# Seven state steps with two slots of four panel triples, and the right-hand sides copied earlier

### Which function is being tuned?

```python
p = jnp.einsum('btd,de->bte', xn, w_in)
gB, gC, hA = jnp.split(p[..., :3 * CONV_DIM], 3, axis=-1)
y_a = gC * _causal_dwconv(gB * hA, conv_a_w)
...
def step(S, inp):
    r_t, w_t, k_t, v_t, kk_t, a_t = inp
    sa = jnp.einsum('bhvk,bhk->bhv', S, -kk_t)
    S = (S * w_t[:, :, None, :] + sa[..., None] * (kk_t * a_t)[:, :, None, :]
         + v_t[..., None] * k_t[:, :, None, :])
    return S, jnp.einsum('bhvk,bhk->bhv', S, r_t)
...
y_b = _head_group_norm(y, lnx_w, lnx_b)
bonus = jnp.sum(r4 * k4 * r_k.astype(jnp.float32), axis=-1, keepdims=True) * v4
y_b = (y_b + bonus.reshape(b, t, RWKV_DIM)).astype(xn.dtype) * g
return jnp.einsum('bte,ed->btd', jnp.concatenate([y_a, y_b], axis=-1), w_out)
```

### What was edited?

Each of the state steps 0 to 6 had three slots of fill: slot 0 between `state_rhs` (with `values` or `scores_23`) and `state_sa`, slot 1 between `state_sa` and `state_out`, slot 2 between `state_out` and the next `state_rhs`, with 2, 3 and 3 triples (2, 2 and 3 in step 6). Now slot 0 is gone, and slots 1 and 2 hold 4 triples each. One triple of the slot `("i", 3)` before the steps moves into them, so that each step holds exactly one panel tile: it begins with slot 1 and ends with slot 2. `Y_AT` and `GATED_AT` are spread over the slots that are left. On VectorE, `rhs_out(s + 1)` moves from the head of the next step to between `ready((s, 2))` and `from_products((s, 2))`; so a step's last `conv_in`, `conv_out`, `y_var` and its `bonus_gated` now stand behind the copy of the right-hand sides and ahead of the next step's masks.

```diff
--- before.py
+++ after.py
@@ -586,12 +586,12 @@
 
 
 FILL = [("i", 0, 3), ("i", 1, 3), ("i", 2, 2)]
-FILL += [(s, l, k) for l in range(1, LEVELS) for s, k in (("x", 2), ("z", 1))] + [("i", 3, 2)]
-FILL += [(s, f, 2 if f == 0 or (s, f) == (6, 1) else 3) for s in range(7) for f in range(3)]
-Y_AT = {(2, 0): ("mean", 0), (2, 1): ("sums", 0), (2, 2): ("split", 0), (3, 0): ("spread", 0),
-        (4, 0): ("mean", 1), (4, 1): ("sums", 1), (4, 2): ("split", 1), (5, 0): ("spread", 1)}
+FILL += [(s, l, k) for l in range(1, LEVELS) for s, k in (("x", 2), ("z", 1))] + [("i", 3, 1)]
+FILL += [(s, f, 4) for s in range(7) for f in (1, 2)]
+Y_AT = {(2, 1): ("mean", 0), (2, 2): ("sums", 0), (3, 1): ("split", 0), (3, 2): ("spread", 0),
+        (4, 1): ("mean", 1), (4, 2): ("sums", 1), (5, 1): ("split", 1), (5, 2): ("spread", 1)}
 LO_AT = ((0, 6), (1, 1), (1, 3), (1, 5))
-GATED_AT = {(0, 0): (0, 1), (0, 1): (2,), (0, 2): (3,)}
+GATED_AT = {(0, 1): (0, 1), (0, 2): (2, 3)}
 
 
 def filler(first, tiles):
@@ -1163,7 +1163,6 @@
                 values(c)
             if ahead:
                 scores_23(c + 1, TB)
-            fill((s, 0))
             state_sa(s)
             fill((s, 1))
             if ahead:
@@ -1495,11 +1494,8 @@
             bk_tokens(0, q)
         for s in range(2 * TT - 1):
             c, d = divmod(s, 2)
-            gates_out((s, 0))
-            y_parts((s, 0))
             state_sa(s)
             y_state(s)
-            hi_halves(panel_ends((s, 0)))
             gates_out((s, 1))
             y_parts((s, 1))
             if d == 0 and c < TT - 1:
@@ -1510,9 +1506,8 @@
             hi_halves(panel_ends((s, 1)))
             gates_out((s, 2))
             y_parts((s, 2))
-            for f in (0, 2):
-                for j in GATED_AT.get((s, f), ()):
-                    gate_scaled(j)
+            for j in GATED_AT.get((s, 2), ()):
+                gate_scaled(j)
             hi_halves(panel_ends((s, 2)))
         s = 2 * TT - 1
         mix_hi(0, 0, 0, 1)
@@ -1981,27 +1976,26 @@
         scores_1(0, 4)
         ready(("i", 3))
         from_products(("i", 3))
+        rhs_out(0)
         for s in range(2 * TT - 1):
             c, d = divmod(s, 2)
             ahead = d == 1 and c < TT - 1
-            rhs_out(s)
             if ahead:
                 scores_23(c + 1, TB)
-            for f in range(2):
-                ready((s, f))
-                from_products((s, f))
-                for j in GATED_AT.get((s, f), ()):
-                    bonus_gated(j)
+            ready((s, 1))
+            from_products((s, 1))
+            for j in GATED_AT.get((s, 1), ()):
+                bonus_gated(j)
             state_next(s)
             y_out(s)
             if ahead:
                 scores_1(c + 1, TB)
             ready((s, 2))
+            rhs_out(s + 1)
             from_products((s, 2))
             for j in GATED_AT.get((s, 2), ()):
                 bonus_gated(j)
         s = 2 * TT - 1
-        rhs_out(s)
         mix_lo(0, 0, 0, 1, (0,))
         y_centred(TT - 2)
         y_weighed(TT - 2)
```

### What does the profiler show before the change?

One profiled execution on the slowest core, in us unless ns is written; L12 is line 12 of the kernel. 1 busy time (PEld: TensorE's weight loads), 2 busy tenths in 40 slices (PEclk: granted clock), 3 DMA queues, 4 the chain that ended last, 5 costly groups with the idle time before them and its releaser, 6 DMA issues.

```text
span 1885.8 us, 28421 instructions
## 1 busy us (share of the span) xinstructions
PE 1867.0 (99%) x11745; PEld 1509.2 (80%) x11745; DVE 1153.5 (61%) x1707; ACT 742.8 (39%) x1074; POOL 30.1 (2%) x72
## 2 busy tenths in 40 slices
PE   8999999999999999999999999999999999999999
PEld 5688778888888897877777788889787777778887
DVE  5854577776673365366787755444546787864534
ACT  5623435222222355333553344235533444334431
POOL 3000000100000000000000000000000000000000
PEclk9999999999999999999999999999999999999999
DMA  4220115333322422222122322251122222222232
GB/s 154 89 67 27 47 63 163 90 89 104 99 89 91 163 71 68 68 86 83 64 78 72 101 68 79 89 164 61 54 81 90 67 68 90 90 67 68 76 104 89
DMA packets 163964, 161.53 MB, mean 86 GB/s; under 512 B 13876, under 2 KB 146266, under 8 KB 163834
## 3 DMA queue, kind: packets, MB, share of 16 engines
q1 hardware_dynamic: 163136, 158.99, 26.7%
q10 hardware_dynamic: 698, 0.71, 0.1%
HBM read 157.59 MB, written 2.10 MB: 85 GB/s over the span
## 4 chain that ended last, share of the span: by engine, by line
PE 97%; DVE 1%; ACT 1%; DMA 0%; issue 0%; ACTq 0%; DVEq 0%
PE psum L638 76%; PE psum L2130 6%; PE psum L628 2%; PE psum L2676 2%; PE psum L2653 1%; PE psum L2633 1%; PE psum L2661 1%; PE psum L573 1%; PE psum L1012 1%; PE psum L1027 1%; PE psum L1041 1%; PE psum L582 0%; PE psum L2758 0%; PE psum L766 0%; DVE w_lo L425 0%; ACT w_hi L2865 0%
## 5 line engine op out<-in xcount | busy, mean ns | idle before, releaser
L638 PE MATMUL psum<-h_hi,w_hi 128*128 128x512 f32 x1376 | 549.5, 399 | 0.1
L638 PE MATMUL psum<-h_hi,w_lo 128*128 128x512 f32 x1376 | 536.7, 390 | 0.0
L638 PE MATMUL psum<-h_lo,w_hi 128*128 128x512 f32 x1376 | 536.7, 390 | 0.0
L425 DVE TENSOR_TENSOR w_lo<-w_raw,w_hi 128x2048 fp32r<-128x2048 f32 (+1 forms) x135 | 283.9, 2103 | 278.3 <-ACT w_hi L2865 265.5
L638 PEld LDWEIGHTS psum<-h_hi,w_hi 128*128 128x128 f32 x1376 | 258.4, 188 | 73.6 <-issue 16.4
L638 PEld LDWEIGHTS psum<-h_hi,w_lo 128*128 128x128 f32 x1376 | 258.4, 188 | 54.5
L638 PEld LDWEIGHTS psum<-h_lo,w_hi 128*128 128x128 f32 x1376 | 258.7, 188 | 51.4 <-issue 0.2
L2865 ACT ACTIVATE w_hi<-w_raw 128x2048 fp32r<-128x2048 f32 (+1 forms) x98 | 167.2, 1706 | 250.9 <-PE psum L638 246.3
L638 PE MATMUL psum<-w_hi,h_hi 128*128 128x512 f32 (+1 forms) x448 | 171.6, 383 | 0.1
L638 PE MATMUL psum<-w_lo,h_hi 128*128 128x512 f32 (+1 forms) x448 | 168.0, 375 | 0.0
L638 PE MATMUL psum<-w_hi,h_lo 128*128 128x512 f32 (+1 forms) x448 | 167.9, 375 | 0.0
(11 more groups left out here) (387 smaller groups left out, 2535.3 us busy)
## 6 DMA issues: line engine op xcount, KB each, us to landing
w_raw<-in_w_in_dram SPq DMA_DIRECT2D x162, 512.0 KB, 4.5
w_raw<-in_w_up_dram SPq DMA_DIRECT2D x40, 512.0 KB, 5.1
w_raw<-in_w_out_dram SPq DMA_DIRECT2D x24, 512.0 KB, 4.6
w_raw<-in_w_br_dram SPq DMA_DIRECT2D x48, 256.0 KB, 2.9
w_raw<-in_w_down_dram SPq DMA_DIRECT2D x22, 512.0 KB, 4.2
first_raw<-in_w_in_dram SPq DMA_DIRECT2D x8, 512.0 KB, 7.9
x_first<-in_x_dram SPq DMA_DIRECT2D x4, 512.0 KB, 5.1
up_raw<-in_w_up_dram SPq DMA_DIRECT2D x4, 512.0 KB, 7.8
```

What stands on the lines that cost most here:

```text
L425: eng.eng.tensor_tensor(m.wl[:, g % 2, 0:n], m.raw[:, g % 2, 0:n], m.wh[:, g % 2, 0:n].bitcast(F32), ALU.subtract).then_inc(eng.done, 1)
L638: last = pe.eng.matmul(out, a(k), b(k), start=(opens and k == 0 and i == 0), stop=(k == kt - 1 and i == 2), skip_group_check=ks is not None)
```

### What were the times without the change?

| | us |
| --- | --- |
| median of 3 runs | 1888.78 (1886.81 to 1889.3) |
| the profiled execution, whole | 1887.57 |
| its span, first to last instruction | 1885.8 |
| TensorE busy with matmuls | 1867.0 (99% of the span) |
| VectorE busy | 1153.5 (61%) |
| ScalarE busy | 742.8 (39%) |
| mean granted TensorE clock | 1.000 |

### What did the forecast say?

TensorE's instruction supply was taken to bound the kernel: 9.06 us of new waits less 1.4 us of slot boundaries gives 7.6 us more, 1895.2 on the profiled execution, 1896.4 on the median; forecast 1895.5 us, range 1893.5 to 1898.

### Did it help?

The kernel now needs 0.54% more time.

The changed kernel is slower: 1898.55 us (median, 1898.14 to 1899.41) against 1887.99 us for the kernel before (median of four executions), a ratio of 1.0054 (95% interval 1.0042 to 1.0065), or 10.6 us. The forecast was 1895.5 us. The profiled execution took 1898.94 us, its span 1897.1 us.

What follows compares the result with a forecast made beforehand.

Steps and rivals of the forecast that it cites:

- What bounds the kernel: Whole span: TensorE is busy 99%, idle 18.8 us; a new wait there is paid in full unless a later one swallows it.
- ScalarE's queue: Work queued on ScalarE ahead of `chunk_sa` taken as costing nothing; in step 1 the fill hides it by 0.5 us.
- The waits: TensorE waits for masks in steps 1, 3, 5, the late copy in 6, the shifted `conv_out` chain in 7: 9.06 us.
- The boundaries: State steps: seven removed slot boundaries save 0.2 us each, 1.4 us in all, bounds 1.0 to 1.8 us.
- The clock: Rival, chance 0.13: step 1's idleness brings back a half-pace matmul stretch costing 1.2 to 5 us; 1896.7 to 1900.5, centre 1898.5.
- the wider one: Whole-kernel range 1892.0 to 1899.0 us, taking in part of the bare-wait rival and most of the clock rival.
- The earlier copy: Copy ahead of the last slot's products delays masks in steps 1 and 5 and shifts step 7's `conv_out` chain by 1.1 us.
- The even steps: Steps 0, 2 and 4: the copy fits behind `values`, so no new TensorE wait.

Runs made afterwards that it cites:

- the run with three slots in step 4: Kernel before with two slots of four triples in steps 0, 2 and 6 only, step 4 keeping three slots: 1888.12 us, 0.9995 of before.
- bonus-later run: Changed kernel with the two bonus instructions ahead of step 1's masks moved behind them, to that step's first slot: 1895.3 us, 1.0038 of the kernel before.
- the one with the copy back: Changed kernel, two slots kept, with the right-hand-side copy back at the head of the step, behind the last slot's products: 1896.32 us, 1.0047 of before.
- longer-wait run: Changed kernel with bonus moved later, odd-step masks ahead of the slot's products, and step 3's first mask written three times: 1896.76 us, 1.0048 of before.
- the run with two slots in the even steps: Kernel before with two slots of four triples in even steps only, copy early only where an even step follows: 1887.78 us, 0.9998 of before.

### Why was the prediction right in sign and short in size?

- *What bounds the kernel* was right: each new wait of TensorE was paid in full, none was swallowed later. The stretch grew by 10.77 us, 10.1 without the triple that moved into it, and the median by 10.6. That ScalarE's queue costs nothing was right too: the trace shows no wait of TensorE for `chunk_sa`.
- *The waits* were right one by one: 3.46, 1.6, 2.2, 0.7 and 1.1 us forecast, 3.42, 1.57, 2.17, 0.58 and 1.18 measured; 9.06 against 8.92 in sum. The working that gave them (when is the last operand of `state_sa` ready, with VectorE's list in order) needs durations and starts only.
- *The boundaries* were mis-sized: 0.2 us per slot, measured 0.26 in the changed kernel (1.8 us instead of 1.4 in all) and 0.3 in the run with three slots in step 4. The 0.26 us that the rows gave before the spacing of the small matmuls was taken off was nearer.
- *The clock* is the term that failed. The forecast's sum left it at zero and gave the rival a chance of 0.13, with 1898.5 us as its centre; the runs showed it in all four profiles with a wait of 2.8 us or more, and it made the time 3.2 us longer. The forecast's own range, 1893.5 to 1898, missed the 1898.55 us; the wider one, 1892.0 to 1899.0, holds it because most of this rival had been taken in. That the rival's centre was met to 0.1 us is luck: it priced one slow stretch, in step 1, at 1.2 to 5 us, and there were two of 1.6 us, in steps 1 and 5. The Trainium skill's warning (TensorE: Matmul & The Clock Gate, "Why this matters for your kernels") deserved more than the chance it got. The traces agree with it, with drops behind 2.80, 3.02 and 3.42 us, and show them behind 1.84 and 2.17 us too. That the kernel before showed no such gap after its start was no evidence against it, since the change itself makes the gap.
- *The earlier copy* was rightly forecast to cost in steps 1, 5 and 7. On three slots it costs 2.8 us and gains nothing; on two slots it gains 0.7 us in step 6 and costs more elsewhere.
- *The even steps* were right: no wait in steps 2 and 4.

What stays open is what decides the drop, behind waits of 1.8 to 2.2 us above all. In the profiles it came behind 1.84 and twice behind 2.17, and not behind 1.85 and 2.17 of the bonus-later run; behind 1.57 us it came in none of nine cases, behind 2.80 and more in all four, though the mean clocks of two executions without a trace (1892.13 and 1895.9 us, both 1.000) speak for none there. The kernels with a drop in step 1 (the changed one, twice, and the one with the copy back) also had one in step 5; whether the first makes the second likelier was not tried.

### What carries over to other kernels?

A filler slot that looks like an overhead may be the cover of a PSUM bank's reader: before removing it, ask for every bank that the next matmul writes who reads it last and how long that takes. When an instruction is moved up in an in-order list, price what it overtakes by who waits for that, and not by the moved instruction alone. A wait of some microseconds that the change puts on TensorE should be priced with a possible stretch at half the clock behind it, here 1.6 to 2.8 us each.

### What did the runs show of the hardware that was not expected?

The lower level does not always start with the first matmul behind a wait. In step 1 of the changed kernel the first four matmuls of the slot ran at full pace, 1 us, before the pace halved (208.57); in the longer-wait run even the small matmuls were slow (L1104 1.12 us instead of 0.68). And the granted clock of the kernel's first 20 us is not always in the records: matmuls there run at half pace in the kernel before too, under a granted clock of 1.00, while in the run with two slots in the even steps the window from 10 to 20 us reads 0.67. So an execution's mean granted clock of 0.998 does not by itself mean a drop in the state steps; only the windows tell.
